# Down-projection tiles placed between the up-projection pairs, with four column groups accumulating at once

**Trace summary.** One profiled execution on the slowest core, in us unless ns is written; L12 is line 12 of the kernel. 1 busy time (PEld: TensorE's weight loads), 2 busy tenths in 40 slices (PEclk: granted clock), 3 DMA queues, 4 the chain that ended last, 5 costly groups with the idle time before them and its releaser, 6 DMA issues.

```text
span 710.1 us, 8162 instructions; the slowest of 8 cores (699.0 to 710.1 us)
## 1 busy us (share of the span) xinstructions
PE 632.4 (89%) x3017; PEld 403.7 (57%) x3017; DVE 600.5 (85%) x791; ACT 522.7 (74%) x678; POOL 0.9 (0%) x7
## 2 busy tenths in 40 slices
PE   4799999999999998799898899998999984898773
PEld 2456597579687554455455455555555552665352
DVE  3779955887899998798997989998898997798797
ACT  3789747865887866789685878787788875677672
POOL 0000000000000000000000000000000000000000
PEclk9999999999999999799999999999999999799997
DMA  8999999998899999999999999999999999999941
GB/s 271 339 346 342 343 326 341 340 342 288 275 316 345 282 351 344 346 342 347 320 290 337 337 340 349 339 337 327 347 349 344 336 327 347 347 346 336 328 170 31
DMA packets 31860, 227.41 MB, mean 320 GB/s; under 512 B 3595, under 2 KB 3595, under 8 KB 4619
## 3 DMA queue, kind: packets, MB, share of 16 engines
q1 hardware_dynamic: 31821, 226.89, 95.1%
HBM read 226.35 MB, written 0.52 MB: 320 GB/s over the span
## 4 chain that ended last, share of the span: by engine, by line
DMA 42%; PE 30%; DVE 19%; ACT 6%; issue 2%; SPq 1%; DVEq 0%; ACTq 0%
DMA raw<-w_all 42%; PE ps L945 29%; DVE w_lo L522 12%; ACT w_hi L294 3%; DVE ff L738 1%; SPq L252 1%; ACT x_full L400 1%; DVE z L729 1%; PE ps L971 1%; ACT probs L339 0%; DVE z L856 0%; DVE z L760 0%; DVE z L853 0%; DVE z_stat L762 0%; DVE z L756 0%
## 5 line engine op out<-in xcount | busy, mean ns | idle before, releaser
L522 DVE TENSOR_TENSOR w_lo<-raw,w_hi 128x1024 fp32r<-128x1024 f32 x424 | 499.4, 1220 | 81.8 <-ACT w_hi L294 79.7
L294 ACT ACTIVATE w_hi<-raw 128x1024 fp32r<-128x1024 f32 x424 | 434.7, 1058 | 141.7 <-DMA raw<-w_all 89.2
L945 PE MATMUL ps<-w_hi,x_hi 128*66 128x512 f32 x352 | 140.9, 400 | 4.5 <-ACT w_hi L294 2.4
L945 PE MATMUL ps<-w_hi,x_lo 128*66 128x512 f32 x352 | 139.3, 396 | 0.0
L945 PE MATMUL ps<-w_lo,x_hi 128*66 128x512 f32 x352 | 111.7, 399 | 3.4 <-DVE w_lo L522 3.3
L945 PE MATMUL ps<-w_lo,h_t 128*128 128x512 f32 x176 | 65.9, 458 | 14.9 <-DVE w_lo L522 14.7
L945 PE MATMUL ps<-w_hi,ext_hi 128*68 128x512 f32 x160 | 64.5, 403 | 11.2 <-ACT w_hi L294 11.2
L945 PEld LDWEIGHTS ps<-w_lo,x_hi 128*66 128x66 f32 x352 | 47.5, 138 | 40.5 <-DVE w_lo L522 9.4
L945 PEld LDWEIGHTS ps<-w_hi,x_hi 128*66 128x66 f32 x352 | 48.6, 138 | 37.6 <-issue 5.9
L945 PE MATMUL ps<-w_hi,h_t 128*128 128x512 f32 x176 | 60.8, 429 | 9.5 <-DVE h_t L748 5.9
L945 PEld LDWEIGHTS ps<-w_hi,x_lo 128*66 128x66 f32 x352 | 48.7, 138 | 31.6 <-issue 1.2
(11 more groups left out here) (154 smaller groups left out, 521.1 us busy)
## 6 DMA issues: line engine op xcount, KB each, us to landing
raw<-w_all SPq DMA_DIRECT2D x202, 1024.0 KB, 29.3
raw<-x_scores SPq DMA_DIRECT2D x4, 1024.0 KB, 27.7
raw<-x_sums SPq DMA_DIRECT2D x4, 1024.0 KB, 19.6
raw<-w_all SPq DMA_DIRECT2D x4, 512.0 KB, 17.1
ln_rows<-ln_rows SPq DMA_DIRECT2D x4, 512.0 KB, 20.7
consts<-const_in SPq DMA_DIRECT2D x1, 840.0 KB, 12.7
ext_raw<-x_ext_t SPq DMA_DIRECT2D x1, 544.0 KB, 3.8
x_rows<-x_tok SPq DMA_DIRECT2D x1, 528.0 KB
```

The costliest lines, as they stand in the source:

```text
L294: act.activation(w_hi[s][:, :], raw[SLOT[n]][:, HW * (i % 2):HW * (i % 2) + HW], ACT.Copy).then_inc(half_hi, 1)
L522: dve.tensor_tensor(w_lo[s][:, :], raw[SLOT[n]][:, HW * (i % 2):HW * (i % 2) + HW], w_hi[s][:, :].bitcast(F32), ALU.subtract).then_inc(hal ...
L945: return pe.matmul(dst, left, right, start=start, stop=stop)
```

**Old kernel.**

| | us |
|---|---|
| three timed executions | 714.97, 715.84, 722.67 |
| median | 715.84 |
| profiled execution: span of its slowest core (core 7) | 710.1 |
| profiled execution: spans of all cores | 699.0 to 710.1 |
| busy in that span: PE, DVE, ACT | 632.4, 600.5, 522.7 |
| loaded: 226.35 MB | 320 GB/s mean over the span |

**Computes.**

```python
def conv_ffn(x, w_up, w_ffn_conv, b_ffn_conv, w_down):
    hid = jnp.einsum('bsd,df->bsf', x, w_up)               # 2048 -> 2 * 5632
    hid = causal_dwconv(hid, w_ffn_conv, b_ffn_conv)       # width 3, per channel
    val, gate = hid[..., :D_FF], hid[..., D_FF:]
    return jnp.einsum('bsf,fd->bsd', jax.nn.silu(gate) * val, w_down)   # 5632 -> 2048

def reference(x, ...):                                     # float32, DEPTH = 1
    alpha = (2 * DEPTH) ** 0.25
    mix = hybrid_mixer(x, ...)    # short convolutions beside four mLSTM heads, output projection
    x = layer_norm(alpha * x + mix, ln1_g, ln1_b)
    ff = conv_ffn(x, ...)
    return layer_norm(alpha * x + ff, ln2_g, ln2_b)
```

**Modification.** The up and down stages become one stage of 132 tiles. After the up tiles of pair p come the four down tiles (one for each column group) of pair p - 1; ten down tiles are left for after the last up tile. The four column groups accumulate at the same time in PSUM banks 4 to 7, so the turned hidden rows have banks 2 and 3 alone in place of six. The places of the taps, the gating, the residual and the closing of each column group move with the new order; the last pair's come a few halves sooner after its up tiles (`hurry`). The weights are laid out in DRAM in the new order.

```diff
-          ("out", 16), ("up", 2 * NF), ("down", NF))
+          ("out", 16), ("ffn", 3 * NF))
...
+def _ffn_order():
+    for p in range(PAIRS):
+        for s in range(2):
+            for r in range(4):
+                yield "up", p, s, r
+        if 1 <= p < PAIRS - 2:
+            for g in range(4):
+                yield "down", p - 1, g, 0
+        if p == PAIRS - 2:
+            for g in range(2):
+                yield "down", p - 1, g, 0
+    for q, g in ((3, 2), (3, 3), (2, 0), (2, 1), (1, 0), (1, 1), (2, 2), (1, 2), (2, 3), (1, 3)):
+        yield "down", PAIRS - q, g, 0
+
+
+FFN = list(_ffn_order())
+UP_END = {(p, s): UP + 2 * n + 1 for n, (kind, p, s, r) in enumerate(FFN) if kind == "up" and r == 3}
+DOWN_AT = {(p, g): UP + 2 * n for n, (kind, p, g, _) in enumerate(FFN) if kind == "down"}
+DOWN_END = [DOWN_AT[PAIRS - 1, g] + 1 for g in range(4)]
...
+RES_AT = UP_END[2, 0]
...
         def hid_bank(p, s):
-            return 2 + 2 * (p % 3) + s
+            return 2 + s
...
             def copy_down(g):
-                act.wait_ge(half_done, DN + DN_HALVES * (g + 1))
+                act.wait_ge(half_done, DOWN_END[g] + 1)
                 if g:
-                    act.wait_ge(read_dve, group_read(len(GROUPS) - 4 + g - 1)[1])
-                act.activation(down_lo[:, :], ps[OWN:P, g % 2, :], ACT.Copy).then_inc(down_copied, 1)
+                    act.wait_ge(down_added, g)
+                act.activation(down_lo[:, :], ps[OWN:P, 4 + g, :], ACT.Copy).then_inc(down_copied, 1)
...
                 for p in range(PAIRS):
-                    r = i - UP - 16 * p
+                    hurry = p == PAIRS - 1
                     for s in range(2):
-                        if r == 8 * s + 14:
+                        if i == UP_END[p, s] + (4 if hurry else 7):
                             copy_hidden(p, s)
-                        if r == 8 * s + 16:
+                        if i == UP_END[p, s] + (5 if hurry else 9):
                             first_tap(p, s)
-                    if r == 29:
+                    if i == UP_END[p, 1] + (6 if hurry else 12):
                         silu(p)
-                    if r == 39:
+                    if i == UP_END[p, 1] + (8 if hurry else 14):
                         split_h(p)
                 for g in range(3):
-                    if i == DN + DN_HALVES * (g + 1) + 4:
+                    if i == DOWN_END[g] + 4:
                         copy_down(g)
...
             def add_down(g):
-                n, cols = GROUP_OF[DN] + g, slice(512 * g, 512 * g + 512)
-                dve.wait_ge(half_done, DN + DN_HALVES * (g + 1))
+                cols = slice(512 * g, 512 * g + 512)
+                dve.wait_ge(half_done, DOWN_END[g] + 1)
...
                 for part in range(4):
-                    if i == UP + 34 + part:
+                    if i == RES_AT + part:
                         residual(part // 2, part % 2)
...
                         if r == 8 * s + 16:
+                        if i == UP_END[p, s] + (5 if hurry else 9):
                             later_tap(p, s, 1)
-                        if r == 8 * s + 16:
                             later_tap(p, s, 2)
-                    if r == 38:
+                    if i == UP_END[p, 1] + (7 if hurry else 13):
                         gated(p)
-                    if r == 39:
+                    if i == UP_END[p, 1] + (8 if hurry else 14):
                         split_h(p)
                 for g in range(3):
-                    if i == DN + DN_HALVES * (g + 1) + 8:
+                    if i == DOWN_END[g] + 4:
                         add_down(g)
...
+                if i in DOWN_OF:
+                    (p, g), half = DOWN_OF[i], i % 2
+                    k = 4 * p + 2 * half
+                    return [(h_t[:, k + b, :, :].rearrange("p s t -> p (s t)"), None, slice(512 * b, 512 * b + 512),
+                             ps[:, 4 + g, :], k + b == 0, k + b == NF - 1) for b in range(2)]
...
+                if i in DOWN_OF:
+                    pe.wait_ge(h_l, DOWN_OF[i][0] + 1)
...
-                if DN <= i < DN + DN_HALVES and i % 2 == 0:
-                    pe.wait_ge(h_l, (i - DN) // 2 + 1)
...
             def turn_hidden(p, s):
                 pe.wait_ge(read_act, group_read(GROUP_OF[UP] + 2 * p + s)[1])
-                if p >= 3:
-                    pe.wait_ge(taps_done, 4 * (2 * (p - 3) + s + 1))
+                if p >= 1:
+                    pe.wait_ge(taps_done, 4 * (2 * (p - 1) + s + 1))
...
-                        if i == UP + 16 * p + 8 * s + 12:
+                        if i == UP_END[p, s] + (2 if p == PAIRS - 1 else 5):
                             turn_hidden(p, s)
```

More of the change, by code:

```diff
@@ L43 @@
 TW, HW = 2048, 1024
+PAIRS = NF // 4
 STAGES = (("q", 8), ("k", 8), ("o", 8), ("scores", 4), ("conv_a", 12), ("sums", 4), ("conv_b", 8), ("v", 8), ("conv_c", 4),
-          ("out", 16), ("up", 2 * NF), ("down", NF))
+          ("out", 16), ("ffn", 3 * NF))
 FIRST = {}
@@ L51 @@
 N_HALVES = 2 * N_TILES
-Q, K, O, S, CA, U, CB, V, CC, OUT, UP, DN = (FIRST[n] for n, _ in STAGES)
-PAIRS = NF // 4
-DN_HALVES = NF // 2
+Q, K, O, S, CA, U, CB, V, CC, OUT, UP = (FIRST[n] for n, _ in STAGES)
+def _ffn_order():
[15 more added lines that the diff above has]
+DOWN_END = [DOWN_AT[PAIRS - 1, g] + 1 for g in range(4)]
 CONV = [CA, CA + 8, CA + 16, CB, CB + 8, CC]
@@ L60 @@
     + [("out", g, OUT + 8 * g, 8) for g in range(4)] \
-    + [("up", u, UP + 8 * u, 8) for u in range(2 * PAIRS)] + [("down", g, DN + DN_HALVES * g, DN_HALVES) for g in range(4)]
+    + [("up", 2 * p + s, UP_END[p, s] - 7, 8) for p in range(PAIRS) for s in range(2)]
+DOWN_OF = {at + b: (p, g) for (p, g), at in DOWN_AT.items() for b in range(2)}
 GROUP_OF = {f + j: n for n, (_, _, f, c) in enumerate(GROUPS) for j in range(c)}
@@ L214, in build @@
         silu_done, h_full, h_h, h_l = sem("silu_done"), sem("h_full"), sem("h_h"), sem("h_l")
-        down_copied, ln2_step, out_ready, stored = sem("down_copied"), sem("ln2_step"), sem("out_ready"), sem("stored")
+        down_copied, down_added, ln2_step, out_ready, stored = sem("down_copied"), sem("down_added"), sem("ln2_step"), sem("out_ready"), sem("stored")
         def group_read(n):
@@ L265, in _ @@
                         sp.dma_start(ln_rows[:, r, :], ln1_rows[r].partition_broadcast(OWN)).then_inc(ln_in, 16)
-                if n == UP // 2 + 32:
+                if n == RES_AT // 2 + 8:
                     sp.wait_ge(res_step, 4)
@@ L413, in copy_hidden @@
             def copy_hidden(p, s):
-                act.wait_ge(half_done, UP + 16 * p + 8 * s + 8)
+                act.wait_ge(half_done, UP_END[p, s] + 1)
                 if p >= 2:
@@ L751, in add_down @@
             def add_down(g):
-                n, cols = GROUP_OF[DN] + g, slice(512 * g, 512 * g + 512)
-                dve.wait_ge(half_done, DN + DN_HALVES * (g + 1))
+                cols = slice(512 * g, 512 * g + 512)
+                dve.wait_ge(half_done, DOWN_END[g] + 1)
                 if g == 0:
                     dve.wait_ge(res_step, 4)
-                dve.scalar_tensor_tensor(z[0:OWN, cols], z[0:OWN, cols], ALPHA, ps[0:OWN, n % 2, :], ALU.mult,
+                dve.scalar_tensor_tensor(z[0:OWN, cols], z[0:OWN, cols], ALPHA, ps[0:OWN, 4 + g, :], ALU.mult,
                                          ALU.add).then_inc(z_step, 1)
@@ L759, in add_down @@
                 dve.wait_ge(down_copied, g + 1)
-                dve.tensor_tensor(z[0:OWN, cols], z[0:OWN, cols], down_lo[:, :], ALU.add).then_inc(read_dve, 1)
-                dve.wait_ge(*group_read(n))
+                dve.tensor_tensor(z[0:OWN, cols], z[0:OWN, cols], down_lo[:, :], ALU.add).then_inc(down_added, 1)
+                dve.wait_ge(down_added, g + 1)
                 dve.bn_stats(z_stat[0:OWN, g, :], z[0:OWN, cols]).then_inc(z_step, 1)
@@ L886, in terms @@
                              ps[0:TOK, bank, 0:HD], r == 0 and b == 0, r == count - 1 and b == 3) for b in range(4)]
-                if kind == "down":
-                    return [(h_t[:, 2 * r + b, :, :].rearrange("p s t -> p (s t)"), None, slice(512 * b, 512 * b + 512),
-                             ps[:, bank, :], r == 0 and b == 0, r == count - 1 and b == 1) for b in range(2)]
                 hi, lo, rows = {"o": (ext_hi, ext_lo, EXT), "conv": (ext_hi, ext_lo, EXT), "out": (y_hi, y_lo, TOK),
@@ L1097 @@
     conv = {x: tiles(w_in[:, at[x]:at[x] + W_CONV], 4, 512) for x in "chb"}
-    w_up = tiles(a["w_up"][0], 4, 512).reshape(2, PAIRS, 4, P, TW).transpose(1, 0, 2, 3, 4).reshape(-1, P, TW)
+    w_up = tiles(a["w_up"][0], 4, 512).reshape(2, PAIRS, 4, P, TW)
+    w_down = tiles(a["w_down"][0], 4, 512).reshape(4, PAIRS, P, TW)
+    w_ffn = np.stack([w_up[s, p, r] if kind == "up" else w_down[s, p] for kind, p, s, r in FFN])
     w_all = np.concatenate(
@@ L1104 @@
         + [tiles(w_in[:, at["v"]:at["v"] + W_ML], 8, HD)] + [conv["b"][4:]]
-        + [tiles(w_out, 4, 512), w_up, tiles(a["w_down"][0], 4, 512)])
```

(1 more changed line is left out.)

**Effect.** Slower: a run takes 0.61% more time than it did.

| | before | after |
|---|---|---|
| median of the timed executions (21 each), us | 715.02 | 719.92 |
| ratio to the kernel before, 95% interval | | 1.0061 [1.0039, 1.0083] |
| profiled execution: its own time, us | not listed | 718.62 |
| its slowest core | core 7, span 710.1 | core 5, span 716.7 |

A forecast was written before the change was run, and what follows sets the result against it. The prediction took the weight loads to bound the kernel where the change acts, with TensorE and VectorE full in the end. It summed 715.8 + 6.2 + 1 - 2 = 721 and predicted 720.5 us, range 711 to 727.

The forecast's parts named there:

- weights bound the middle: Up and down stages: DMA share 1.00 at 344 and 341 GB/s, so interleaving evens out only idle time.
- The rival by which smoother work would lift the loads to 349 GB/s: Middle: lifting VectorE's nearly full share speeds loads from 344 GB/s, 4.4 us; two closings hidden; about 711 us; no own chance.
- the closings would lie in the drain: End of kernel: all four column groups finish within the last six tiles, so three closings add 6.2 us to the drain.
- after the loads stop at about 683 us: End of the kernel before: from there the remaining half tiles are split and multiplied, with TensorE and VectorE both full.
- the thirteen half tiles of the forecast: Work left after the loads stop: TensorE 14.37 us for 50 matmuls, VectorE 14.8 us for 13 splits without a gap.
- the middle gives 2 us back: Middle: 2 us gained by quicker catch-up after the first layer norm and no wait for the last hidden pair.
- the last pair's taps cost 1 us: Just ahead of the drain: the last pair's convolution taps may cost 1 us that the arriving tiles do not hide.
- quicker catch-up: After the first layer norm: catch-up no longer falls together with the residual additions; part of the 2 us given back.

**Why the prediction was right, and where its sum was not.**

The kernel became slower by 4.9 us (715.02 to 719.92, ratio 1.0061 [1.0039, 1.0083]), and the main cause is the one that the prediction named. A finished group of output columns is closed by adding it to `z`, which takes VectorE 2.06 us. With four column groups accumulating to the end, three closings moved from the load-bound middle, where they were hidden, to the end of the kernel, two of them into the drain behind the last load, where VectorE was already full. Two experiments show it from both sides. The changed kernel with these three closings cut to 16 of 512 columns measured 0.9977 [0.9945, 1.0009] of the kernel before: the slowdown was gone. The old order of tiles with nothing but its three closings moved to the same late places, and the PSUM banks that this needs, measured 1.0072 [1.0042, 1.0102].

- That weights bound the middle, so that interleaving up and down tiles gains no rate: right. The DMA share was 1.00 in the long middle stretches of both kernels, at 344 and 341 GB/s before and 340 and 339 after. The rival by which smoother work would lift the loads to 349 GB/s did not come; its own terms (721 less 4.4 and two closings) also add up to 712.5 us, not to the 711 given.
- That the closings would lie in the drain and cost 6.2 us: the mechanism was right, the term too large for what the traces show. From the last load to the end a core took 15.8 us before and 19.8 us after (medians), 4.0 us more. Two more closings lie behind the last load; the first one ends 2.2 us ahead of it and is partly hidden in waiting for tiles (on the slowest core it held the next split up by 1.3 of its 2.06 us), and the third takes up 0.8 us for which VectorE had waited for TensorE's last matmuls before. With the closings late in the old order the same stretch took 20.4 us, and with narrow closings in the new order 15.9. By time, narrowing the closings was worth 6.0 us in one pair of kernels and 5.8 us in another, with intervals (about 3 us to either side) that hold 4 and 6.2 alike.
- That "after the loads stop at about 683 us" the drain begins: so for VectorE on that core, which had no gap between its splits from there on, but not for the loads: the rate fell, and the last load ended at 693.7 us. Only 15.7 to 16.4 us of a core's time lie behind its last load, the second layer norm included. On core 5 of the same execution VectorE's splits ran without a gap from 683.1 us, just ahead of the end of its last load at 684.2 us, so the thirteen half tiles of the forecast do not hold for every core.
- That the middle gives 2 us back: not shown. The wait for the last hidden pair did go (TensorE stood 5.9 us for it near 603 us before, and not after), but where the loads set the pace this brought no time that shows. The way from the first matmul of the up stage to the last load took 399.5 us before and 396.8 after in the two profiled executions, but 399.6 us in the kernel that differs from the changed one only in a later load of the layer norm's rows. With the late closings narrowed the new order measured 0.9977 [0.9945, 1.0009] and, with those rows loaded later as well, 1.0001 [0.9972, 1.0030]: both intervals hold 1.
- That the last pair's taps cost 1 us: not shown either, since the old order with late closings alone, where no taps come near the end, was as slow as the change (ratios 1.0072 and 1.0061). A gain of 2 us and a cost of 1 us that do not show, and closings of 6.2 us where the end grew by 4.0, cancelled to within a microsecond: that the total came so close is partly luck.
- What it did not see: it expected a "quicker catch-up" behind the first layer norm, and instead SyncE stood 18.9 us in front of the load of the second layer norm's rows, with the loads down to 67 GB/s. This looked like the whole slowdown and no run shows a cost: with that load put seven tiles later the wait was gone and the changed kernel still measured 1.0082 [1.0054, 1.0110] of the kernel before; with a wait as long, but a shallower dip of the loads, made in the old kernel, that one measured 0.9976 [0.9954, 0.9998]. VectorE was busy through the whole gap, on tiles loaded earlier.

What stays open is whether the 2 us between the growth of the end (4.0 us) and the time that the narrow closings gave back (5.8 and 6.0 us) are real; the intervals do not tell. That VectorE is the engine that pays is read from the chain that ended last; the runs move or narrow a closing as a whole, with ScalarE's copy of 0.59 us in it.

**What to carry to other kernels.**

In a kernel that is bound by its loads, ask of a reordering what it moves past the last load: here three closings of 2.06 us, two of them behind it and one just ahead, lengthened the end by 4.0 us, while in the middle they showed no cost. Letting all accumulators finish together puts all their epilogues at the end. A gap in the loads is not a loss by its looks alone: see whether the engine that uses the tiles went idle (here VectorE did not, with the loads down to 67 GB/s), and take the gap away in one kernel and make it in the other before you believe it.

**What the runs showed of the hardware.**

Around the load of a layer norm's rows, one DRAM row spread over 64 partitions, 2 x 512 KB, the stream falls far beyond the bytes of that load. With the second layer norm's rows among full tiles in the queue, one core moved 149 to 221 GB/s for some 15 us at a DMA share of 0.96 to 1.06, where full tiles alone move 340. In the kernel before, every core's rate fell below 250 GB/s for 6 us or more ahead of the landing of both such pairs, the first layer norm's and the second's. That the rows cause it is read from this coincidence; no run takes them out. With the queue run dry around it, the same load landed in 7.2 us (24.4 us in the full queue of the kernel before). A share near 1.00 thus went with less than half the rate here: the share says that the DMA engines have packets, not how many bytes they move.
